# Last block of w_co tile by tile beside the norm, and router scores with tokens on partitions

**Profile.** One profiled execution on the slowest core, in us unless ns is written; L12 is line 12 of the kernel. 1 busy time (PEld: TensorE's weight loads), 2 busy tenths in 40 slices (PEclk: granted clock), 3 DMA queues, 4 the chain that ended last, 5 costly groups with the idle time before them and its releaser, 6 DMA issues.

```text
span 2554.2 us, 31372 instructions
## 1 busy us (share of the span) xinstructions
PE 2346.0 (92%) x11118; PEld 1855.7 (73%) x11118; DVE 1552.0 (61%) x1750; ACT 1223.7 (48%) x1398; POOL 299.2 (12%) x174
## 2 busy tenths in 40 slices
PE   8999999899999999999997599999999999999990
PEld 8888688567889998887886476666666666666660
DVE  4232576554336543226344588888888888888865
ACT  5111333453333432225232376776666766777651
POOL 0000000000000000000000112222222222223212
PEclk9999999999999999999998799999999999999995
DMA  5333133103325553332224499999999999999975
GB/s 195 94 95 99 42 99 99 50 26 143 113 91 156 174 182 123 99 99 87 75 82 165 146 392 399 411 403 403 397 397 397 411 402 396 395 410 404 402 301 219
DMA packets 136989, 579.26 MB, mean 227 GB/s; under 512 B 18088, under 2 KB 20320, under 8 KB 82400
## 3 DMA queue, kind: packets, MB, share of 16 engines
q1 hardware_dynamic: 131808, 561.67, 58.8%
q0 software_dynamic: 5120, 16.79, 2.1%
HBM read 570.01 MB, written 25.17 MB: 233 GB/s over the span
## 4 chain that ended last, share of the span: by engine, by line
PE 59%; DMA 19%; DVE 12%; issue 5%; ACT 4%; POOL 0%; DVEq 0%; SPq 0%; ACTq 0%; POOLq 0%
PE psd L725 36%; DMA e_raw<-in_w_gate_dram 10%; DMA e_raw<-in_w_down_dram 8%; DVE e_lo L2050 5%; PE psx L1114 3%; PE psx L1115 2%; ACT e_hi L1519 2%; PE psd L1142 2%; DVE y_sb L2173 1%; PE psd L1017 1%; PE psd L1018 1%; PE psd L1019 1%; PE psx L1033 1%; PE psx L1032 1%; PE psx L1034 1%
## 5 line engine op out<-in xcount | busy, mean ns | idle before, releaser
L2050 DVE TENSOR_TENSOR e_lo<-e_raw,e_hi 128x2048 fp32r<-128x2048 f32 x320 | 721.0, 2285 | 138.9 <-ACT e_hi L1519 137.5
L1519 ACT ACTIVATE e_hi<-e_raw 128x2048 fp32r<-128x2048 f32 x320 | 602.1, 1912 | 88.5 <-DMA e_raw<-in_w_gate_dram 65.9
L1629 DVE TENSOR_TENSOR w_lo<-w_raw,w_hi 128x1024 fp32r<-128x1024 f32 (+1 forms) x240 | 291.0, 1213 | 554.0 <-ACT w_hi L1192 553.8
L1192 ACT ACTIVATE w_hi<-w_raw 128x1024 fp32r<-128x1024 f32 (+1 forms) x240 | 252.0, 1050 | 681.2 <-PE psd L725 643.2
L1114 PE MATMUL psx<-e_hi,xt_pair 128*128 128x512 f32 x1024 | 430.5, 420 | 67.9 <-DVE e_lo L2050 62.3
L1115 PE MATMUL psx<-e_lo,xt_pair 128*128 128x512 f32 x1024 | 418.3, 408 | 0.0
L1114 PEld LDWEIGHTS psx<-e_hi,xt_pair 128*128 128x128 f32 x1024 | 204.3, 200 | 139.9 <-DVE e_lo L2050 91.8
L660 POOL DMA_INDIRECT y_rows<-y_sb,put_idx x32 | 208.0, 6500 | 592.9 <-DVE y_sb L2173 592.9
L1142 PE MATMUL psd<-e_raw,he 128*128 128x512 f32 x512 | 233.4, 599 | 3.4 <-DVE y_sb L2173 3.4
L1115 PEld LDWEIGHTS psx<-e_lo,xt_pair 128*128 128x128 f32 x1024 | 204.3, 199 | 41.8
L725 PE MATMUL psd<-act_hi,w_hi 128*128 128x512 f32 x576 | 224.2, 389 | 0.0
(11 more groups left out here) (327 smaller groups left out, 3259.6 us busy)
## 6 DMA issues: line engine op xcount, KB each, us to landing
e_raw<-in_w_gate_dram SPq DMA_DIRECT2D x128, 1024.0 KB, 11.2
e_raw<-in_w_up_dram SPq DMA_DIRECT2D x128, 1024.0 KB, 7.8
e_raw<-in_w_down_dram SPq DMA_DIRECT2D x128, 1024.0 KB, 10.1
w_raw<-in_w_in_dram SPq DMA_DIRECT2D x72, 512.0 KB, 3.6
w_raw<-in_w_ckv_dram SPq DMA_DIRECT2D x64, 512.0 KB, 3.7
w_raw<-in_w_out_dram SPq DMA_DIRECT2D x32, 512.0 KB, 3.6
w_raw<-in_w_cq_dram SPq DMA_DIRECT2D x32, 512.0 KB, 3.6
w_raw<-in_w_co_dram SPq DMA_DIRECT2D x32, 512.0 KB, 3.7
```

The costliest lines, as they stand in the source:

```text
L1192: act.activation(w_hi[j % 2][:, :, 0:w], w_raw[j % 4][:, :, 0:w], ACT.Copy).then_inc(hi_done, 1)
L1519: act.activation(e_hi[n][:, :], raw_at(b, r)[:, :], ACT.Copy).then_inc(e_hi_done, 1)
L1629: dve.tensor_tensor(w_lo[j % 2][:, :, 0:w], w_raw[j % 4][:, :, 0:w], w_hi[j % 2][:, :, 0:w].bitcast(F32), ALU.subtract).then_inc(lo_done, 1)
L2050: dve.tensor_tensor(e_lo[n][:, :], raw_at(b, r)[:, :], e_hi[n][:, :].bitcast(F32), ALU.subtract).then_inc(e_lo_done, 1)
```

**Old kernel.**

- three runs, us: 2553.60, 2560.83, 2559.45; median 2559.45
- profiled execution, us: 2556.15, its span 2554.2
- busy share of the span: PE 92%, PEld 73%, DVE 61%, ACT 48%, POOL 12%
- mean granted TensorE clock: 0.962
- chain that ended last: PE 59%, DMA 19%, DVE 12%, issue 5%, ACT 4%
- mean DMA rate over the span: 227 GB/s

**Task.**

```python
def rmsnorm(x, g):
    y = xf * lax.rsqrt(jnp.mean(xf * xf, axis=-1, keepdims=True) + EPS)
    return y * g
...
x += memory_cross_attn(rmsnorm(x, norm_x_g), mem_n, w_cq, w_ckv, w_co)   # ends in (p @ v) @ w_co
h = rmsnorm(x, norm_ffn_g)
g_logits = h @ w_group + b_group            # 4 groups
e_logits = h @ w_router + b_router          # 4 x 8 experts
# top-1 group, top-2 experts in it, gates; tokens sorted into blocks per expert
y = segment_sum(silu(xb @ w_gate[e]) * (xb @ w_up[e]) @ w_down[e], weighted by the gates)
out = rmsnorm(x + y, final_norm_g)
```

**Change tried.** In the last block of w_co the token tiles become the outer loop and the heads the inner one (`x_out_tile`), so that each tile's bank is complete before the next one's products begin. VectorE and ScalarE add, square, root and scale each tile as it comes (`row_norm`, one root per tile). The transposes of tile 0 stand between the products of tiles 2 and 3; the transposes of this norm go to the banks psd. The router's products take the tile of h_t (128 x 128) as weights and move the 36 router columns, so that the scores come out with tokens on partitions in psx[0]; the copies to r_log_t and the transposes back are gone. h_t lies at another place in SBUF, since the values' folded weights are still read where it was.

```diff
--- before.py
+++ after.py
@@ -142,7 +142,7 @@
         e_raw = [at(f"e_raw{r}", [P, 2048], (0, 8, 16, 24, 32, 40, 120)[r]) for r in range(7)]
         e_hi = [at(f"e_hi{r}", [P, 2048], (48, 56, 64, 128, 182)[r], F32R) for r in range(5)]
         e_lo = [at(f"e_lo{r}", [P, 2048], (72, 80, 88, 174, 190)[r], F32R) for r in range(5)]
-        h_t = at("h_t", [P, KT, T], 96)
+        h_t = at("h_t", [P, KT, T], 64)
         xg = at("xg", [BLOCK, D], 96)
         y_sb = at("y_sb", [BLOCK, D], 104)
         xt_pair = at("xt_pair", [P, KT, 2 * BLOCK], 112, F32R)
@@ -152,7 +152,6 @@
         he_pair = at("he_pair", [P, FT, 2 * BLOCK], 202, F32R)
         ffn_xs = [at(f"ffn_xs{r}", [P, D], 182 + 8 * r) for r in range(2)]
         w_r = at("w_r", [P, KT, 64], 168)
-        r_log_t = at("r_log_t", [64, T], 172)
         fin_gain = at("fin_gain", [P, D], 80)
         y_back = [at(f"y_back{t}", [P, 2, D], 16 * t) for t in range(TT)]
         xs_f = at("xs_f", [P, D], 128)
@@ -300,8 +299,8 @@
         xl_done, xl_max, x_exp, x_prob, xt_done, xp_high, xp_low, v_high, v_low, vw_high, vw_low, xo_done = (
             sem(s) for s in ("xl_done", "xl_max", "x_exp", "x_prob", "xt_done", "xp_high", "xp_low", "v_high", "v_low",
                              "vw_high", "vw_low", "xo_done"))
-        r_land, r_done, r_out, r_back, r_chose, r_neg, r_exp, r_rank, r_row, slot_summed, slot_made, slot_high = (
-            sem(s) for s in ("r_land", "r_done", "r_out", "r_back", "r_chose", "r_neg", "r_exp", "r_rank",
+        r_land, r_done, r_chose, r_neg, r_exp, r_rank, r_row, slot_summed, slot_made, slot_high = (
+            sem(s) for s in ("r_land", "r_done", "r_chose", "r_neg", "r_exp", "r_rank",
                              "r_row", "slot_summed", "slot_made", "slot_high"))
         more_done, route_consts = sem("more_done"), sem("route_consts")
         e_land = [sem(f"e_land{r}") for r in range(7)]
@@ -631,7 +630,6 @@
                                pattern=[[1, P]], channel_multiplier=-1).then_inc(route_consts, 1)
             pool.wait_ge(r_done, TT)
             pool.memset(xg[:, :], 0.0).then_inc(xg_zero, 1)
-            pool.wait_ge(r_back, 1)
             pool.memset(he[:, :, :], 0.0).then_inc(xg_zero, 1)
 
             pool.wait_ge(slot_made, 2)
@@ -748,7 +746,7 @@
                     with pe.Fori(0, n) as i:
                         one(i)
 
-            def turn_norm(name, src, tiles=None):
+            def turn_norm(name, src, tiles=None, banks=psx):
 
                 for t in tiles or range(NORM_N[name]):
                     pe.wait_ge(n_xs, XS_AT[name] + t + 1)
@@ -758,7 +756,7 @@
                             pe.wait_ge(n_lo, q - 3)
                         for k in range(4):
                             kt = 4 * g + k
-                            ins = pe.transpose(psx[g][:, P * k:P * k + P], src[t % 2][:, kt * P:kt * P + P], ident[:, :])
+                            ins = pe.transpose(banks[g][:, P * k:P * k + P], src[t % 2][:, kt * P:kt * P + P], ident[:, :])
                         ins.then_inc(n_turned, 1)
 
             def turn_input(kt):
@@ -1049,31 +1047,46 @@
                 value_weights(0, h)
             pe.wait_ge(xp_low, N)
             x_out(0)
-            with pe.Fori(1, SEG_N["co"]) as i:
+            with pe.Fori(1, SEG_N["co"] - 1) as i:
                 for h in range(X_H):
                     value_weights(i, h)
                 x_out(i)
 
+            def x_out_tile(i, t):
+                pe.wait_ge(bank_free[t], first["co"] + i)
+                for h in range(X_H):
+                    pe.wait_ge(vw_low, i * X_H + (h + 1))
+                    for m in range(MT):
+                        a, c = p_hi[:, h, m, P * t:P * t + P], p_lo[:, h, m, P * t:P * t + P]
+                        pe.matmul(psx[t][:, :], a, vw_hi[:, h, m, :], start=(h == 0 and m == 0), stop=False)
+                        pe.matmul(psx[t][:, :], a, vw_lo[:, h, m, :], start=False, stop=False)
+                        ins = pe.matmul(psx[t][:, :], c, vw_hi[:, h, m, :], start=False,
+                                        stop=(h == X_H - 1 and m == MT - 1))
+                ins.then_inc(xo_done, 1)
+
+            for h in range(X_H):
+                value_weights(SEG_N["co"] - 1, h)
+            for t in range(TT - 1):
+                x_out_tile(SEG_N["co"] - 1, t)
+            turn_norm("ffn", ffn_xs, (0,), psd)
+            x_out_tile(SEG_N["co"] - 1, TT - 1)
+
             def route(t):
 
                 pe.wait_ge(n_lo, 4 * (NORM_AT["ffn"] + t + 1))
+                if t == 0:
+                    pe.wait_ge(bank_free[0], first["co"] + SEG_N["co"])
                 for kt in range(KT):
-                    ins = pe.matmul(psd[t][0:64, 0:P], w_r[:, kt, :], h_t[:, kt, P * t:P * t + P],
+                    ins = pe.matmul(psx[0][:, 64 * t:64 * t + G + NE], h_t[:, kt, P * t:P * t + P], w_r[:, kt, 0:G + NE],
                                     start=(kt == 0), stop=(kt == KT - 1))
                 ins.then_inc(r_done, 1)
 
-            turn_norm("ffn", ffn_xs, (0, 1))
             pe.wait_ge(r_land, 4 * 16)
             pe.wait_ge(route_consts, 1)
             for t in range(TT):
+                if t + 1 < TT:
+                    turn_norm("ffn", ffn_xs, (t + 1,), psd)
                 route(t)
-                if t + 2 < TT:
-                    turn_norm("ffn", ffn_xs, (t + 2,))
-            for t in range(TT):
-
-                pe.wait_ge(r_out, t + 1)
-                ins = pe.transpose(psx[0][:, 64 * t:64 * t + 64], r_log_t[:, P * t:P * t + P], ident[0:64, 0:64])
-            ins.then_inc(r_back, 1)
 
             pe.wait_ge(r_chose, 1)
             for t in range(TT):
@@ -1248,15 +1261,18 @@
                     act.wait_ge(n_turned, 4 * (NORM_AT[name] + t) + g + 1)
                     turned_out(t, g)
 
+            def part_square(name, i, m):
+                act.wait_ge(bank_free[m], i + (first[name] + 1))
+                c = span(i * 512, 512)
+                part = sq_part[:, m, span(i, 1)]
+                act.wait_ge(q_sq, i * TT + (SQ_AT[name] + m))
+                act.activation(sq_part_junk[name][:, :], x_res[:, m, c], ACT.Square, accum_out=part).then_inc(q_sq, 1)
+
             def part_squares(name):
 
                 def go(i):
                     for m in range(TT):
-                        act.wait_ge(bank_free[m], i + (first[name] + 1))
-                        c = span(i * 512, 512)
-                        part = sq_part[:, m, span(i, 1)]
-                        act.wait_ge(q_sq, i * TT + (SQ_AT[name] + m))
-                        act.activation(sq_part_junk[name][:, :], x_res[:, m, c], ACT.Square, accum_out=part).then_inc(q_sq, 1)
+                        part_square(name, i, m)
                 return go
 
             def turned_to(hi):
@@ -1484,7 +1500,8 @@
                         if j < 8 or not last:
                             split("co", i, j)
                     weights_out(i, h)
-                part_squares("co")(i)
+                if not last:
+                    part_squares("co")(i)
 
             with act.Fori(0, SEG_N["co"] - 1) as i:
                 co_block(i, False)
@@ -1493,10 +1510,14 @@
             def h_out(t, g):
                 if g % 2 == 0:
                     act.activation(h_t[:, 4 * g:4 * g + 4, P * t:P * t + P],
-                                   psx[g][:, :].rearrange("p (k n) -> p k n", k=4), ACT.Copy).then_inc(n_hi, 1)
-
-            root(0, TT)
+                                   psd[g][:, :].rearrange("p (k n) -> p k n", k=4), ACT.Copy).then_inc(n_hi, 1)
+
             for t in range(TT):
+                part_square("co", SEG_N["co"] - 1, t)
+                if t >= 2:
+                    turned_tile("ffn", t - 2, h_out)
+                root(t, 1)
+            for t in (TT - 2, TT - 1):
                 turned_tile("ffn", t, h_out)
             def e_split(b, r, more=False):
 
@@ -1517,10 +1538,6 @@
                     act.wait_ge(e_used, used_count(b - 1, r + RING) if r < 3 else b * 12 + (r - 8))
                 n = slot_at(b, r)
                 act.activation(e_hi[n][:, :], raw_at(b, r)[:, :], ACT.Copy).then_inc(e_hi_done, 1)
-
-            for t in range(TT):
-                act.wait_ge(r_done, t + 1)
-                act.activation(r_log_t[:, P * t:P * t + P], psd[t][0:64, 0:P], ACT.Copy).then_inc(r_out, 1)
 
             for t in range(TT):
                 act.wait_ge(r_neg, 1)
@@ -1696,7 +1713,7 @@
                         dve.wait_ge(n_turned, q + 1)
                         dve.wait_ge(n_hi, 4 * base + 2 * t + k // 2 + 1)
                         dve.tensor_copy(h_t[:, 4 * k:4 * k + 4, P * t:P * t + P],
-                                        psx[k][:, :].rearrange("p (k n) -> p k n", k=4)).then_inc(n_lo, 2)
+                                        psd[k][:, :].rearrange("p (k n) -> p k n", k=4)).then_inc(n_lo, 2)
 
             def norm(name, dst, g, lo, n_gain):
 
@@ -2024,6 +2041,20 @@
             x_turned(X_H * TT - 1)
```

(21 more changed lines are left out.)

**Forecast.** Bound by a serial stretch from w_co's last product to the router's biased scores, 30.9 us; 1.9 + 5.7 + 14.2 + 0.4 gives 22 us, about 9 us less. Likeliest 2550 us, 8 in 10 between 2545 and 2556.

**After the run.** Change in run time: -0.29%.

The changed kernel takes 2552.4 us (median of 20 runs, 2543.71 to 2560.32) against 2559.35 us before (20 runs, 2553.6 to 2564.06): a ratio of 0.9971, 95% interval 0.9962 to 0.9980, so by that ratio about 7.4 us less, between 5 and 10 (the two medians lie 6.95 us apart). Its profiled execution took 2553.8 us, with a span of 2552.0 us.

The account below looks back on a forecast made before the run.

Parts of the forecast that it names:

- the sum: From last addition into x_res to r_log: 1.9 + 5.7 + 14.2 + 0.4 us, 22 us in place of 30.9.
- the side that had 0.36: Whole kernel: time within 0.3% of before, chance 0.36.
- The wait filled: After w_co's products TensorE goes on without pause through three turns (3 x 1.90 us) and the router's products; tile 3's norm fits beside.
- The added turn of tile 0: Tile 0's turns, 1.90 us, come ahead of tile 3's products, so TensorE ends its products about 1.9 us later.
- The scores' products: Router's products with tokens as weights: 32 records at 3.4 to 3.7 us a tile, 14.2 us for four.
- a fall of the clock as the way to the other side: TensorE at 1.2 GHz from the products' end on: 20 us become 40, kernel about 2570 us; slower had chance 0.04.
- The copies and transposes gone: Between router's scores and r_log: the copies and four transposes of the scores disappear; no separate size given.
- the routing chain behind r_log: The routing work after the biased scores, claimed to be untouched by the change.
- The gain reaches the end: Weight stream, full through the experts, restarts only after the routing chain, so the gain of about 9 us should reach the end.

**Why the kernel became faster, and less than the sum said.**

**The main cause.** The kernel became 0.29% faster (ratio 0.9971, 0.9962 to 0.9980; 2552.4 against 2559.35 us), because the last block's products with w_co, done tile by tile, fill TensorE's wait for the norm. Before, TensorE worked only 5.32 us of the 11.8 us behind the last product, and its granted clock there was 0.71; after, it is busy throughout at clock 1.00 until the last tiles' scores. With this order alone, the router's scores left as they were, the stretch from the last fold of w_co to the biased scores fell from 53.0 to 44.6 us, and the ratio was 0.9963. With the scores' new orientation alone it was 54.5 us, and the ratio 1.0000.

**The forecast.** It was 2550 us, between 2545 and 2556, faster by over 0.3% with 0.6: time and direction held. The median is just short of the 0.3%, on the side that had 0.36. In the whole time a gain of 9 us, as the sum had it, would lie inside the measured 5 to 10 us; that it came out smaller is read from the traces.

**The wait filled: right.** The sum had TensorE go from the last product through three turns (the 16 transposes of a tile) and four tiles' scores without a pause, with tile 3's norm beside it. The trace shows that chain without a gap. The added turn of tile 0 ahead of tile 3's products took 1.75 us (1.9 in the sum).

**The scores' products: the step that failed.** The sum took 14.2 us for four tiles, 3.4 to 3.7 us each, at full clock. The first two took 3.50 us each, as estimated. The last two took 10.01 us together (64 records, two for each product), not 7.1, so all four took 17.0 us: the clock fell to 1.2 GHz in the middle of them. The forecast named a fall of the clock as the way to the other side, but as an all-or-nothing case from the end of the products on; what came is a small part of it, in the last tiles only. In a second execution of the same kernel they took 8.17 us. So 22 us in the sum became about 24 us, and from the last fold of w_co to the biased scores the kernel took 6.7 us less than before in the place of 9; in the second execution it was 8.4 us less.

**What made the clock fall.** TensorE had no idle time ahead of it: it was busy 12.30 of 12.30 us, then 5.00 of 5.00 while the clock fell. What it did was products that move 36 columns. With the same products made to move 128 columns the clock held at 1.00, the 64 records took 7.16 us, and the stretch 43.6 us; with 64 router columns as weights and 128 tokens moving it held as well (7.13 us). In the old order, with 36 columns, it fell too (9.74 us). That the fall goes with the narrow products and not with an idle engine rests on three profiles with 36 columns and three with 128; why the moment differs between executions stays open.

**The copies and transposes gone: right, but given back behind r_log.** They took 0.76 us between the last scores and the biased scores (r_log). A hand-over of 0.12 us is left there (scores done at 1392.43, r_log at 1392.55), so 0.64 us were won. The forecast called the routing chain behind r_log untouched; there it missed. GpSimd's memset of the gather buffer, which starts when the last scores are done, and VectorE's small copy right behind r_log meet. Memset and copy, first of before, then of after:

```profile
1393.03 1.80 POOL L633 MEMSET xg<- 64x2048 f32 x1 [199.79 <-PE psd L1061]
1394.08 0.80 DVE g_log L2058
```
```profile
1392.48 1.80 POOL L632 MEMSET xg<- 64x2048 f32 x1 [194.93 <-PE psx L1080]
1392.89 1.43 DVE g_log L2092
```

The copy took 0.80 us before and 1.43 us after, and in both it ended 0.04 to 0.05 us behind the memset, at 1394.88 (memset to 1394.83) and 1394.32 (memset to 1394.28): so 0.63 of the 0.64 us went back. Before, the copies and transposes had given the memset a head start. The Trainium skill, page "SBUF — State Buffer", section "SBUF: two separate sides", calls the port pair that VectorE and GpSimd share an exclusive lock, held for a whole instruction, at which the other blocks; on VectorE's side it means operations in a two-port mode, and it counts an f32 copy within SBUF among these. The trace agrees: the copy's end follows the memset's in all six profiles, and the copy lasted 0.79 us where the memset had a head start of 1.05 us and 1.43 us where it had 0.41 us. No run moved the memset alone, so the lock as the cause is argued from these times and not tested by itself.

**The gain reaches the end: right.** From the last fold to the experts' first product it took 101.7 us before and 95.6 us in the first profile of after, 6.1 us less, which is 6.7 less the copy's 0.6; the runs differ by about 7.4 us (5 to 10). The first product's rows, of before and of after:

```profile
1442.39 0.77 PE psx L1114
```
```profile
1441.76 0.77 PE psx L1127
```

The weight stream behind it is as full as before: 402 GB/s between 1600 and 2000 us before, 401 after.

**What to carry to other kernels.**

Where an engine waits for a chain of the others (norm, root, scaling), reorder the last block of its products so that each tile is complete early; here that was worth 8.4 us of a 53 us stretch with no instruction saved. Check a change of orientation by the granted clock, not by the records alone: here the new orientation saved 0.14 us a tile (3.50 against 3.64 us) and cost 1.2 to 3.0 us in clock. And when a step is taken out of a chain, look at what else had started at its beginning: here a memset lost its head start, and the copy that ran beside it became longer by nearly all that had been won.

**What the runs showed that was not expected.**

- TensorE's clock fell to 0.50 while the engine was busy without a break, under f32 products with 128 x 128 weights and 36 columns moved; in three profiles with such products it fell each time, in three profiles with 128 columns moved it stayed at 1.00 in this place.
- Moving 128 columns in place of 36 cost 3.57 against 3.50 us for 32 records at full clock, so the number of columns hardly sets the pace there; what does was not looked into.
- A copy of 128 x 16 elements took 1.43 us where it began 0.41 us behind the start of a memset of 1.80 us on GpSimd, and 0.80 us where it began 1.05 us behind it.
- Two profiles of nearly the same code lay 5.5 us apart at the same instruction, by dips of the granted clock in work that the change does not touch (one of them: 0.53 against 1.00 from 297 to 302 us).
